# Centring the output weights and the last residual rows of a Hymba-style layer, and scaling its last rows by quarters

## The edit

The four partial reductions of each weight block's rows are done by GpSimd (1024 columns to 64). ScalarE sums the last 64 with a factor of -1/1024 into `wo_off`, and adds that offset when it makes the high part; VectorE adds it when it makes the low part. For the last row tile VectorE also takes the mean of the residual rows and subtracts it. The rows of that tile then have no mean, so its scaling by `ln_g` no longer waits for the statistics: it is done on the first half, the third and the fourth quarter by themselves. The other four row tiles keep their subtraction. The partial sums lie in unused columns of `y_t`.

```diff
--- before.py
+++ after.py
@@ -79,6 +79,7 @@
 TOKEN_TILES = (0, 1, 2, QT, 3)
 SAMPLE_AT = 3
 Y_SLOTS = 3
+WO_SUMS = 4 * SEQ + 16
 
 
 def token_cols(features, k0, k1, c0, c1):
@@ -118,7 +119,9 @@
         new_conv = sb("new_conv", [P, NHP * 2 * (1 + DEC_BATCH)])
         state = sb("state", [P, NHP * 2 * DEC_BATCH])
         ident = sb("ident", [P, P])
-        stat = sb("stat", [P, 66])
+        stat = sb("stat", [P, 80])
+        wo_off = sb("wo_off", [P, KT])
+        sb("wo_gap", [P, 112])
         as_split = ctx.enter_context(ExitStack())
         qk_split = sb("qk_split", [P, 4 * SEQ + 16], F32R, stack=as_split)
         sb("qk_room", [P, Y_SLOTS * D_MODEL - 4 * SEQ - 16], stack=as_split)
@@ -195,6 +198,7 @@
         m_hi_done, m_lo_done, wo_hi_done, wo_lo_done = (
             sem("m_hi_done"), sem("m_lo_done"), sem("wo_hi_done"), sem("wo_lo_done"))
         bn_quarter = sem("bn_quarter")
+        wo_sum, wo_mean, x_mean, y_scaled = sem("wo_sum"), sem("wo_mean"), sem("x_mean"), sem("y_scaled")
         low_read, r_high = sem("low_read"), sem("r_high")
         o_done, r_done, ln_step, ln_sqrt, ln_scaled, ln_done = (
             sem("o_done"), sem("r_done"), sem("ln_step"), sem("ln_sqrt"), sem("ln_scaled"), sem("ln_done"))
@@ -255,6 +259,13 @@
         std = stat[:, 27:28]
 
         bn_last = stat[:, 42:66]
+        bn_x, mv_x = stat[:, 66:78], stat[:, 78:80]
+        half_sums, quarter_sums = y_t[:, WO_SUMS:WO_SUMS + 512], y_t[:, WO_SUMS + 512:WO_SUMS + 768]
+
+        def row_sums(n):
+
+            c0 = WO_SUMS + 768 + n % 3 * 64
+            return y_t[:, c0:c0 + 64]
 
         def tile0(i):
 
@@ -493,6 +504,21 @@
                                  u_s[:, :, DEC_SEQ:DEC_SEQ + 2]).then_inc(new_conv_done, 1)
                 pool.wait_ge(new_conv_done, 2 * i + 2)
 
+            for n in range(KT):
+                raw = wo_raw[:, n * 2048 + 1024:(n + 1) * 2048]
+                pool.wait_ge(wo_in[n], 16)
+                pool.tensor_tensor(half_sums, raw[:, 0:512], raw[:, 512:], ALU.add).then_inc(wo_sum, 1)
+                pool.wait_ge(wo_sum, 4 * n + 1)
+                pool.tensor_tensor(quarter_sums, half_sums[:, 0:256], half_sums[:, 256:], ALU.add).then_inc(wo_sum, 1)
+                pool.wait_ge(wo_sum, 4 * n + 2)
+                pool.tensor_tensor(half_sums[:, 0:P], quarter_sums[:, 0:P], quarter_sums[:, P:], ALU.add)\
+                    .then_inc(wo_sum, 1)
+                pool.wait_ge(wo_sum, 4 * n + 3)
+                if n >= 3:
+                    pool.wait_ge(wo_mean, n - 2)
+                pool.tensor_tensor(row_sums(n), half_sums[:, 0:64], half_sums[:, 64:P], ALU.add).then_inc(wo_sum, 1)
+                pool.wait_ge(wo_sum, 4 * n + 4)
+
             pool.wait_ge(ln_in, 16)
             pool.partition_broadcast(ln_g[:, :], y_t[0:1, 0:D_MODEL]).then_inc(ln_spread, 1)
             pool.partition_broadcast(ln_b[:, :], y_t[0:1, D_MODEL:2 * D_MODEL]).then_inc(ln_spread, 1)
@@ -685,9 +711,12 @@
                     nc.scalar.copy(dst, diagonal_ap(e)).then_inc(so_moved, 1)
 
             def split_wo(n):
-                act.wait_ge(wo_in[n], 16)
-                nc.scalar.copy(wo[:, n * 2048:n * 2048 + 1024], wo_raw[:, n * 2048 + 1024:(n + 1) * 2048])\
-                    .then_inc(wo_hi_done, 1)
+                act.wait_ge(wo_sum, 4 * (n + 1))
+                nc.scalar.activation(row_sums(n), row_sums(n), ACT.Identity, scale=-1.0 / D_MODEL,
+                                     accum_out=wo_off[:, n:n + 1]).then_inc(wo_mean, 1)
+                act.wait_ge(wo_mean, n + 1)
+                nc.scalar.activation(wo[:, n * 2048:n * 2048 + 1024], wo_raw[:, n * 2048 + 1024:(n + 1) * 2048],
+                                     ACT.Identity, bias=wo_off[:, n:n + 1]).then_inc(wo_hi_done, 1)
 
             def split_mix(n):
                 k0, k1, c0, c1 = MIX_SPLITS[n]
@@ -1010,8 +1039,10 @@
             def split_wo_lo(n):
                 dve.wait_ge(wo_hi_done, n + 1)
                 lo = slice(n * 2048 + 1024, (n + 1) * 2048)
-                nc.vector.tensor_tensor(wo[:, lo], wo_raw[:, lo], wo[:, n * 2048:n * 2048 + 1024].bitcast(F32),
-                                        ALU.subtract).then_inc(wo_lo_done, 1)
+                dve.wait_ge(wo_mean, n + 1)
+                nc.vector.scalar_tensor_tensor(wo[:, lo], wo_raw[:, lo], wo_off[:, n:n + 1],
+                                               wo[:, n * 2048:n * 2048 + 1024].bitcast(F32), ALU.add, ALU.subtract)\
+                    .then_inc(wo_lo_done, 1)
 
             def split_mix_first_lo():
                 dve.wait_ge(m_hi_done, 1)
@@ -1180,6 +1211,15 @@
                 dve.wait_ge(res_in[t], 16)
                 if t >= Y_SLOTS:
                     dve.wait_ge(y_out[t % Y_SLOTS], 16 * (t // Y_SLOTS))
+                if t == QT:
+
+                    for h in range(2):
+                        nc.vector.bn_stats(bn_x[:, 6 * h:6 * h + 6], xr[:, h * 512:(h + 1) * 512]).then_inc(x_mean, 1)
+                    dve.wait_ge(x_mean, 2)
+                    nc.vector.bn_aggr(mv_x, bn_x).then_inc(x_mean, 1)
+                    dve.wait_ge(x_mean, 3)
+                    nc.vector.tensor_scalar(xr, xr, mv_x[:, 0:1], None, ALU.subtract).then_inc(x_mean, 1)
+                    dve.wait_ge(x_mean, 4)
                 for h in range(2 if t < QT else 1):
                     c = slice(h * 512, (h + 1) * 512)
                     dve.wait_ge(o_done, 2 * t + h + 1)
@@ -1198,6 +1238,8 @@
                         for q in range(2):
                             nc.vector.bn_stats(bn_last[:, 6 * q:6 * q + 6], y[:, q * 256:(q + 1) * 256])\
                                 .then_inc(bn_quarter, 1)
+                        dve.wait_ge(bn_quarter, 2)
+                        nc.vector.tensor_tensor(y[:, c], y[:, c], ln_g[:, c], ALU.mult).then_inc(y_scaled, 1)
                 if t == QT:
                     for q, bank_ in enumerate((banks[1], sc)):
                         c = slice(512 + q * 256, 768 + q * 256)
@@ -1206,6 +1248,9 @@
                             .then_inc(r_done, 1)
                         dve.wait_ge(r_done, 2 * t + q + 2)
                         nc.vector.bn_stats(bn_last[:, 12 + 6 * q:18 + 6 * q], y[:, c]).then_inc(bn_quarter, 1)
+                        if q == 0:
+                            dve.wait_ge(bn_quarter, 3)
+                            nc.vector.tensor_tensor(y[:, c], y[:, c], ln_g[:, c], ALU.mult).then_inc(y_scaled, 1)
                     dve.wait_ge(bn_quarter, 4)
                     nc.vector.bn_aggr(mv, bn_last).then_inc(ln_step, 1)
                 else:
@@ -1215,8 +1260,13 @@
                 dve.wait_ge(ln_step, done + 1)
                 nc.vector.tensor_scalar(rstd[0:rows, :], mv[0:rows, 1:2], LN_EPS, None, ALU.add).then_inc(ln_step, 1)
 
-                nc.vector.scalar_tensor_tensor(y, y, mv[0:rows, 0:1], ln_g[0:rows, :], ALU.subtract, ALU.mult)\
-                    .then_inc(ln_scaled, 1)
+                if t < QT:
+                    nc.vector.scalar_tensor_tensor(y, y, mv[0:rows, 0:1], ln_g[0:rows, :], ALU.subtract, ALU.mult)\
+                        .then_inc(ln_scaled, 1)
+                else:
+                    c = slice(768, 1024)
+                    nc.vector.tensor_tensor(y[:, c], y[:, c], ln_g[:, c], ALU.mult).then_inc(ln_scaled, 1)
+                    dve.wait_ge(y_scaled, 2)
                 dve.wait_ge(ln_sqrt, t + 1)
                 nc.vector.reciprocal(rstd[0:rows, :], std[0:rows, :]).then_inc(ln_step, 1)
                 dve.wait_ge(ln_step, done + 3)
```

## The computation

```python
mix = jnp.concatenate([att, z], axis=-1)                  # (rows, 1024)
out = jnp.einsum('bte,ed->btd', mix, w_out)               # w_out (1024, 1024)
y = _layer_norm(DEEPNORM_ALPHA * x + out, ln_g, ln_b)

def _layer_norm(x, g, b):
    mu = jnp.mean(x, axis=-1, keepdims=True)
    var = jnp.mean(jnp.square(x - mu), axis=-1, keepdims=True)
    return (x - mu) * lax.rsqrt(var + LN_EPS) * g + b
```

## Baseline

| | |
|---|---|
| median of 3 runs | 355.65 us (352.95 to 355.94) |
| profiled execution: its time, its span | 352.72 us, 350.9 us |
| granted TensorE clock, mean | 0.993 |
| TensorE matmul busy | 341.5 us (97%) |
| VectorE busy | 207.4 us (59%) |
| ScalarE busy | 122.9 us (35%) |
| GpSimd busy | 11.4 us (3%) |
| DMA | 402 GB/s mean, 141.03 MB |

### Profiler output for the unedited kernel

How to read it: one execution, slowest core, us unless ns; L and a number is a source line. 1 busy time by engine, 2 the same in 40 slices (tenths; PEclk the granted TensorE clock), 3 DMA queues, 4 the chain that set the end, 5 groups by cost and what they waited for, 6 DMA issues and landing times.

```text
span 350.9 us, 7296 instructions
## 1 busy us (share of the span) xinstructions
PE 341.5 (97%) x3048; PEld 298.4 (85%) x3048; DVE 207.4 (59%) x397; ACT 122.9 (35%) x249; POOL 11.4 (3%) x28
## 2 busy tenths in 40 slices
PE   8999999999999999999999999999999999999991
PEld 6998888998889889988898899888889887888791
DVE  3744518955254657652546486524546699794874
ACT  5634324342244333422442425224442744310100
POOL 0010000000100000001000000010000000200000
PEclk9999999999999999999999999999999999999997
DMA  8999999999999999999999999999999999999995
GB/s 293 401 423 424 408 422 419 421 423 420 420 418 420 424 421 418 378 420 418 416 417 423 419 418 365 420 403 419 424 422 417 419 410 339 378 400 391 406 356 221
DMA packets 31570, 141.03 MB, mean 402 GB/s; under 512 B 3121, under 2 KB 3505, under 8 KB 26545
## 3 DMA queue, kind: packets, MB, share of 16 engines
q1 hardware_dynamic: 15890, 76.34, 53.4%
q10 hardware_dynamic: 15648, 64.23, 46.3%
HBM read 132.66 MB, written 71.86 MB: 583 GB/s over the span
## 4 chain that ended last, share of the span: by engine, by line
PE 81%; DMA 9%; DVE 6%; ACT 2%; issue 1%; ACTq 0%; DVEq 0%
PE pj_b L1239 9%; DMA w_raw<-in_w_tiles 9%; PE pj_b L1241 8%; PE pj_b L1240 8%; PE pj_a L1239 7%; PE pj_a L1240 6%; PE pj_a L1241 6%; PE sc L1436 4%; PE sc L1402 4%; PE px L1593 3%; PE px L1595 3%; PE px L1594 3%; PE po L1382 2%; PE pt L1368 2%; PE px L1350 2%; DVE rg L974 1%
## 5 line engine op out<-in xcount | busy, mean ns | idle before, releaser
L1239 PE MATMUL pj_b<-x_hi,w_hi 128*128 128x320 f32 x248 | 78.5, 316 | 0.3 <-DVE mix L990 0.3
L1240 PE MATMUL pj_b<-x_lo,w_hi 128*128 128x320 f32 x248 | 76.5, 308 | 0.0
L1241 PE MATMUL pj_b<-x_hi,w_lo 128*128 128x320 f32 x248 | 76.5, 308 | 0.0
L1239 PE MATMUL pj_a<-x_hi,w_hi 128*128 128x256 f32 (+1 forms) x248 | 71.6, 289 | 0.0
L1241 PE MATMUL pj_a<-x_hi,w_lo 128*128 128x256 f32 (+1 forms) x248 | 69.4, 280 | 0.0
L1240 PE MATMUL pj_a<-x_lo,w_hi 128*128 128x256 f32 (+1 forms) x248 | 69.4, 280 | 0.0
L847 DVE TENSOR_TENSOR w_lo<-w_raw,w_hi 128x1024 fp32r<-128x1024 f32 x30 | 36.7, 1223 | 27.5 <-ACT w_hi L510 27.5
L1239 PEld LDWEIGHTS pj_a<-x_hi,w_hi 128*128 128x128 f32 x248 | 46.9, 189 | 6.1 <-issue 5.5
L1239 PEld LDWEIGHTS pj_b<-x_hi,w_hi 128*128 128x128 f32 x248 | 46.5, 188 | 4.8 <-issue 3.6
L510 ACT CAST w_hi<-w_raw 128x1024 fp32r<-128x1024 f32 x30 | 31.4, 1045 | 46.0 <-PE pj_b L1241 28.6
L1241 PEld LDWEIGHTS pj_a<-x_hi,w_lo 128*128 128x128 f32 x248 | 46.7, 188 | 0.0
(11 more groups left out here) (175 smaller groups left out, 470.3 us busy)
## 6 DMA issues: line engine op xcount, KB each, us to landing
k_buf<-in_k_used SPq DMA_DIRECT2D x16, 1280.0 KB, 13.5
v_buf<-in_v_used SPq DMA_DIRECT2D x20, 1024.0 KB, 14.9
out_k_used_out<-in_k_used ACTq DMA_DIRECT2D x16, 1280.0 KB, 20.9
out_v_used_out<-in_v_used ACTq DMA_DIRECT2D x17, 1024.0 KB, 15.9
w_raw<-in_w_tiles SPq DMA_DIRECT2D x30, 512.0 KB, 9.7
out_k_rest_out<-in_k_rest ACTq DMA_DIRECT2D x12, 1024.0 KB, 14.6
out_v_rest_out<-in_v_rest ACTq DMA_DIRECT2D x12, 1024.0 KB, 16.4
wo_raw<-in_w_out SPq DMA_DIRECT2D x8, 512.0 KB, 13.7
```

Source lines behind the costliest of these rows:

```text
L1239: nc.tensor.matmul(out, w_hi[:, w], x_hi[:, c], start=(k == 0), stop=False)
L1240: nc.tensor.matmul(out, w_hi[:, w], x_lo[:, c], start=False, stop=False)
L1241: return nc.tensor.matmul(out, w_lo[:, w], x_hi[:, c], start=False, stop=(k == KT - 1))
```

## A guess before measuring

TensorE was taken to bound the kernel up to the last matmul, then VectorE's last-tile chain. The terms +0.95 + 0.1 - 0.8 gave a quarter of a microsecond slower: 355.9 us, range 353.0 to 358.6.

## On the chip

Change in run time: +1.3%.

The changed kernel takes 360.12 us (median of 4 runs, 359.21 to 360.66) where the kernel before takes 355.0 us (median of 4, 352.95 to 355.94): a ratio of 1.0134, 95% interval 1.0091 to 1.0176. It is slower, and the time lies above the predicted range of 353.0 to 358.6 us.

What follows compares the result with a forecast made beforehand.

Steps and rivals of the forecast that it cites:

- GpSimd keeps pace with the weights and their use, at no more than 3.1 us a block: Weight blocks: GpSimd's four additions of 960 columns in all, up to 3.1 us a block, keep pace with landing and use.
- its rival at 6 us a block and 361 us: GpSimd loses time to VectorE's two-input operations; last block some 10 us late for output projection; slower by over 1%: 0.11.
- The ScalarE term: Before the convolution gate's exponential: two 64-column accumulations with waits, about 0.45 us each; gate some 0.85 us later.
- The end is 0.8 us shorter, and the moved work fits into VectorE's idle time: Last row tile: some 0.8 us go; about 3.5 us moved into 3.7 us idle, fitting or costing 0.2 us.
- up to the last matmul: TensorE bounds the kernel until there, 97% busy; behind it the last row tile's VectorE chain sets the end.
- TensorE's lateness stays in the time: Middle of the kernel: TensorE is late by about 0.95 us at the gate's product, and that stays.

## Review

### Why the prediction was wrong

The change made the kernel 1.34% slower (360.12 against 355.0 us; interval of the ratio 1.0091 to 1.0176); forecast was a quarter of a microsecond slower. The main cause is that ScalarE waits for GpSimd's sums of the weight rows, and VectorE and TensorE wait behind it. With the instructions kept (GpSimd adding zeros) but nobody waiting for the sums the kernel took 356.6 us, a ratio of 1.0027; with no sums 355.87 us, 1.0003.

- **GpSimd keeps pace with the weights and their use, at no more than 3.1 us a block.** This is the step that failed. An undisturbed block does take 3.1 us, but the average is 4.0 us, and the last sum comes at 304.6 us, where VectorE had begun that block's low part at 295.1 us before the change. ScalarE waits for sums seven times, 14.2 us in all, and behind it TensorE waits 6.5 us for gate products and weight blocks, where it waited 0.3 us. Two things were missing.
  - The pace under contention. Where VectorE works on two inputs in SBUF, both engines slow down: GpSimd's 128-column addition takes 1.33 in place of 0.46 us, VectorE's 512-column subtraction 1.31 in place of 0.68 us. While VectorE is idle (275.3 to 281.9 us) or takes a reciprocal, GpSimd's additions keep their short times. Eight blocks at 3.1 us from GpSimd's first addition at 272.9 us would have ended at about 297.7 us, an estimate; they ended at 304.6 us, so some 7 us of the last sum's lateness are this. The prediction had it as its rival at 6 us a block and 361 us. The measured 360.12 us are near that by luck in part: the block was cheaper, and the late start, which the rival did not have, came on top. The Trainium skill, "GPSIMD Engine Reference", section 1 (Specifications), names this sharing of SBUF interfaces with VectorE for instructions with two SBUF inputs; the trace agrees.
  - The late start. GpSimd's first addition stands 8.4 us behind its last copy, with nothing to wait for. One small addition at the start of the program moved the gap there (11.2 us of idle time). TensorE's first wait for a gate product, 2.8 us, was then gone, and the kernel took 358.59 us, a ratio of 1.0094. By this run the late start is the smaller part, about 0.4% with overlapping intervals: of the 8.9 us by which the sums began earlier, 5.9 us went into waiting for weights that had not landed. It may be more, because the weights landed some 4 us later in that execution than in the changed kernel's, and a longer wait of 3.6 us brought TensorE's clock down for 5 us. The Trainium skill, "GPSIMD Engine Reference", section 2.1 (Instruction dispatch), says that a freshly loaded kernel pays about 6 us at its first call; here it is 8.4 us.
- **The ScalarE term: two accumulations with their waits make the gate 0.85 us late, TensorE 0.95 us.** Right as a wait: with no sums and no waits for them, TensorE's wait for a gate product is 1.2 us where it was 0.3 us. It does not show as kernel time: that kernel took 355.87 us, and the one with the last tile's change alone, which lacks these accumulations, 355.73 us.
- **The end is 0.8 us shorter, and the moved work fits into VectorE's idle time.** Right on VectorE: 3.32 us in place of 4.09 us, with 0.30 us of idle time left. It was wrong to count it as kernel time: with the last tile's change alone the kernel took 355.73 us, a ratio of 1.0014 (0.9989 to 1.004). In its profile the last store queues behind the copies of the key and value caches to the output. With one such copy of 1.3 MB left out as well, the last store landed in 2.2 us in place of 5.3 us and the kernel took 351.93 us, a ratio of 0.9925. So TensorE was not the only bound "up to the last matmul": the stream of copies ends at about the same time. The kernel before was not run without that copy, so no run shows the 0.8 us in the time.
- **TensorE's lateness stays in the time.** Mostly. TensorE's side lost 8.1 us between the last round's beginning and the last quarter of the output, but the copies ran on meanwhile: in the changed kernel the DMA share is down to 0.03 before the last stores, and the last one lands in 2.1 us. The spans are 7.9 us apart and the medians 5.1 us; the kernel before was profiled in one of its shortest executions, and whether its longer ones end on the copies is not shown.

Was it the order of ScalarE, whose exponentials queue behind splits that wait? Putting the exponentials first took away TensorE's first wait of 2.8 us and gave 4.0 us of waits in the output projection and two stretches at the lower clock: 361.51 us, a ratio of 1.0193. The sums are late for the projection itself.

Not settled: how the 1.07% of waiting divides between the pace and the late start, since the clock and the landing of the weights took a different part in each run.

### What to carry to other kernels

Price work that is moved to GpSimd in the stretch where it will run: with VectorE busy on two SBUF inputs both engines slow down, and the first use of an operation can cost several microseconds. Compare the time at which its last result is ready with the time at which the last consumer needs it, block by block, not only the cost of one block. And before counting a gain in the last chain of compute, look at the DMA share in the last windows: with a share of 0.75 there the last store took 5.3 us to land, with 0.07 it took 2.2 us.

### What the runs showed of the hardware

- GpSimd's first addition came 8.3 to 11.2 us after the instruction before it, with nothing to wait for (8.4 us in the changed kernel, with a configuration instruction at the front of the gap). Its first broadcast came 7.3 to 9.1 us after the last addition, again with a configuration instruction at the front (304.8 us in the changed kernel). In the kernel before, that instruction stands at 263.3 us, ahead of 35.2 us of waiting for a DMA, so no such gap can be seen.
- GpSimd and VectorE slow each other: additions of 64 columns 0.32 or 1.18 us, of 128 columns 0.46 or 1.33 us; VectorE's scaled subtractions of 1024 columns 1.28 or 1.75 us. In the changed kernel GpSimd's additions are long only beside an instruction of VectorE with two inputs in SBUF, and short beside its reciprocals and its idle time. VectorE's scalar operations with one input are not free of it: with the exponentials first, one on 256 columns took 1.28 us beside an addition, where it took 0.29 us in the kernel before.
- The granted clock did not follow the sum of the waits. With two waits of TensorE of 2.8 and 2.6 us it stayed at 1.00; behind one of 3.6 us (code loaded early) it was at 0.50, the 1.2 GHz level, for some 5 us, which cost 2.4 us; behind waits of 2.3 us (exponentials first) and 2.4 us (sums that nobody waits for) the four microseconds that followed had 0.61 and 0.62.
